# Depthwise convolution in 32 by 32 tiles ahead of the keys' scaling, with its norm beside the second softmax

### Which function is being tuned?

```python
def conv_group(val, gate, conv_w, conv_b, ln_g, ln_b):
    u = val * sigmoid(gate)                     # (1, 256, 512)
    dw = depthwise_causal_conv(u, conv_w) + conv_b      # conv_w: (31, 512)
    return silu(layer_norm(dw, ln_g, ln_b))
def mla_group(...):
    q = rope(rms_norm(q, q_norm)); k = rope(rms_norm(k, k_norm))   # 8 heads of 96
    p = softmax(mask(q @ k.T * 96 ** -0.5))     # two blocks of 128 queries
    return p @ v
mod = silu(c) @ w_ada + b_ada                   # 1024 x 6144: shifts, scales, gates
mixed = concat([y_conv, y_attn]) @ w_out        # 1024 x 1024
x = x + g_a * mixed
# then a mixture of 32 experts, and the second block
```

### What does the change do?

Each tap of a chunk becomes four matmuls of 32 rows by 32 columns, one for each group of 32 channels; tap k writes the 32 partitions of column group k % 4, so that four partial sums arise for each group of rows, which lie in four banks. ScalarE copies them out (`parts`), and four matmuls with a stacked identity add them up. The 32 by 32 diagonals come ready from memory in one transfer of 2 MB; GpSimd makes none. All four chunks run in one piece before the keys are scaled. The eight groups of `w_ada` are put at single places: one beside each step of the softmaxes and five behind the attention's output. The mean, centring and squares of the convolution move to the second softmax, with centring and scaling on GpSimd. The first two columns of `w_out` come before the last four groups of `w_ada` in the stream, and are split before and among the copies of the attention's output.

```diff
@@ -156,9 +157,10 @@
         columns(key, "w_in", c0, width=width)
     columns("w_q", "w_q_b", 0, 2, HEADS * QK, False)
     columns("w_kv", "w_kv_b", 0, 1, HEADS * 128, False)
-    ada(range(4, 12))
-    for j in range(4):
+    for j, groups in ((0, range(4, 8)), (2, range(8, 12))):
+        ada(groups)
         columns(("out", j), "w_out", j * CW)
+        columns(("out", j + 1), "w_out", (j + 1) * CW)
...
-        CONV_BANK = (6, 6, 0, 0)
+        TAP_BANK = (0, 5, 6, 7)
+        by_slot = {(first_split + s) % N_SPLIT: s for s in range(4)}
+        taps = expert_w[by_slot[1]][:, SLOT:].rearrange("p (c k m) -> p c k m", c=KC, m=32)
+        parts = expert_w[by_slot[0]][:, SLOT:].rearrange("p (c r t) -> p c r t", c=KC, r=4)
+        conv_squares = dense_squares[:, KC:2 * KC, :]
...
+                if i == E["ada", 4, 0]:
+                    L.wait_ge(w_used.sem, w_used.at(E["gate23"]))
+                    L.dma_start(expert_w[by_slot[1]][:, SLOT:], a["taps"]).then_inc(
+                        taps_in.sem, taps_in.up("all", 16))
...
-            def conv_taps():
+
+            def conv_chunk(c):
+                if c == 0:
+                    T_.wait_ge(attn.pool.sem, attn.pool.at("pad"))
+                    T_.wait_ge(attn.dve.sem, attn.dve.at(("u", 1)))
+                    T_.wait_ge(attn.act.sem, attn.act.at(("k", 3)))
+                    T_.wait_ge(taps_in.sem, 16)
+                else:
+                    T_.wait_ge(attn.act.sem, attn.act.at(("conv", c - 1)))
                 for k in range(CONV_K):
                     start = PAD - (CONV_K - 1) + k
-                    if k == 0:
-                        T_.wait_ge(attn.pool.sem, attn.pool.at("pad"))
-                        T_.wait_ge(attn.dve.sem, attn.dve.at(("u", 1)))
-                        T_.wait_ge(attn.act.sem, attn.act.at(("k", 3)))
-                    T_.wait_ge(tap_made.sem, tap_made.at(k))
...
-                    last.then_inc(tap_used.sem, tap_used.up(k))
-                    if k % 4 == 0:
-                        g = 4 + k // 4
-                        if g == 4:
-                            T_.wait_ge(attn.dve.sem, attn.dve.at("k_sums"))
-                        else:
-                            ada_columns(g - 1)
-                        ada_group(g, 5)
-                    yield
...
+                    out_at = slice(k % 4 * 32, k % 4 * 32 + 32)
+                    for r in range(4):
+                        at = slice(32 * r, 32 * r + 32)
+                        last = T_.matmul(pair(TAP_BANK[r])[out_at, 1, :], taps[at, c, k, :],
+                                         u_pad[at, c, start:start + T], start=k < 4,
+                                         stop=k + 4 >= CONV_K, skip_group_check=True)
+                last.then_inc(attn.pe.sem, attn.pe.up(("parts", c)))
+
+            def conv_sum(c):
+                T_.wait_ge(attn.act.sem, attn.act.at(("parts", c)))
+                for r in range(4):
+                    last = T_.matmul(pair(0)[32 * r:32 * r + 32, 0, :],
+                                     cst[:, C_STACK:C_STACK + 32], parts[:, c, r, :], start=True,
+                                     stop=True, skip_group_check=True)
+                last.then_inc(attn.pe.sem, attn.pe.up(("conv", c)))
+
+            def next_ada(g):
+                if g > 4:
+                    ada_columns(g - 1)
+                ada_group(g, 5)
 
             T_.wait_ge(attn.act.sem, attn.act.at(("k", 1)))
             T_.matmul(pair(3)[0:QK, 0, :], cst[0:ROPE, C_SHIFT:C_SHIFT + QK], k_rope, start=True,
@@ -681,14 +693,16 @@
                       stop=True).then_inc(attn.pe.sem, attn.pe.up("kr_turned"))
             for t in range(TT):
                 for h in range(HEADS):
-                    c = t * HEADS + h
-                    T_.matmul(bank[5][:, c:c + 1], k_sq[0:NOPE, h, t * P:(t + 1) * P],
+                    c = (TT + t) * HEADS + h
+                    T_.matmul(bank[4][:, c:c + 1], k_sq[0:NOPE, h, t * P:(t + 1) * P],
                               ones[0:NOPE, 0:1], start=True, stop=True)
-                c = TT * HEADS + t
-                last = T_.matmul(bank[5][:, c:c + 1], k_rope_sq[:, t * P:(t + 1) * P],
+                c = 2 * TT * HEADS + t
+                last = T_.matmul(bank[4][:, c:c + 1], k_rope_sq[:, t * P:(t + 1) * P],
                                  ones[0:ROPE, 0:1], start=True, stop=True)
             last.then_inc(attn.pe.sem, attn.pe.up("k_sums"))
-            background(3)
+            for c in range(KC):
+                conv_chunk(c)
+                conv_sum(c)
 
...
+                else:
+                    T_.wait_ge(attn.dve.sem, attn.dve.at(("q_sin", j - 2)))
-                background(1)
...
-                background(6)
+
+            def turn_probabilities(t):
-                    background(4)
+
+            T_.wait_ge(attn.dve.sem, attn.dve.at("scale"))
+            scores(0)
+            T_.wait_ge(attn.act.sem, attn.act.at(("conv", KC - 1)))
+            next_ada(4)
+            turn_probabilities(0)
+            scores(1)
+            next_ada(5)
+            next_ada(6)
+            for c in range(KC):
+                last = T_.matmul(pair(6)[:, 0, :], ones[:, :], conv[:, c, :], start=c == 0,
+                                 stop=c == KC - 1)
+            last.then_inc(mix.pe.sem, mix.pe.up("mean"))
+            turn_probabilities(1)
 
 
             T_.wait_ge(attn.act.sem, attn.act.at(("p", 2, 1)))
@@ -742,16 +770,19 @@
                     last = T_.matmul(dst[:, P:T], v1, pt[:, 2, h, :], start=False, stop=True,
                                      skip_group_check=True)
                 last.then_inc(attn.pe.sem, attn.pe.up(("y", j)))
-                background(1)
-            background(CONV_K)
+            next_ada(7)
+
+
+            T_.wait_ge(mix.pool.sem, mix.pool.at(("conv", KC - 1)))
+            for t in range(TT):
+                last = T_.matmul(bank[6][:, t:t + 1], conv_squares[:, 0, t * P:(t + 1) * P],
+                                 ones[:, 0:1], start=True, stop=True)
+            last.then_inc(mix.pe.sem, mix.pe.up(("conv", "sum")))
+            next_ada(8)
+            spread_root(mix, "conv", 6)
+            for g in range(9, 12):
+                next_ada(g)
             ada_columns(11)
...
-            two_column_products(("out", 0), ("out", 1), 1, 2, wait_y, (4, 5, 6, 7, 0, 1, 2, 3),
-                                conv_norm)
+            two_column_products(("out", 0), ("out", 1), 1, 2, wait_y, (4, 5, 6, 7, 0, 1, 2, 3))
...
+            def copy_parts(c):
+                S.wait_ge(attn.pe.sem, attn.pe.at(("parts", c)))
+                for r in range(4):
+                    done = S.activation(parts[:, c, r, :], pair(TAP_BANK[r])[:, 1, :], ACT.Copy)
+                done.then_inc(attn.act.sem, attn.act.up(("parts", c)))
+
+            def copy_conv(c):
+                S.wait_ge(attn.pe.sem, attn.pe.at(("conv", c)))
+                S.activation(conv[:, c, :], pair(0)[:, 0, :], ACT.Identity,
+                             bias=col("conv_b", c)).then_inc(attn.act.sem,
+                                                             attn.act.up(("conv", c)))
...
+
+            copy_ada(4, 5)
+            exponentials(0, s0)
+            copy_probabilities(0)
+            exponentials(1, s1)
+            copy_ada(5, 5)
+            copy_ada(6, 5)
+            for c in range(KC):
+                S.wait_ge(mix.pool.sem, mix.pool.at(("centred", c)))
+                S.activation(conv_squares[:, c, :], conv[:, c, :], ACT.Square).then_inc(
+                    mix.act.sem, mix.act.up(("conv", "sq", c)))
+            copy_probabilities(1)
+            splits(E["out", 0])
             for j in range(HEADS // 2):
                 S.wait_ge(attn.dve.sem, attn.dve.at(("y", j)))
                 hi(attn, "y_hi", KC + j, normed[:, KC + j, :])
-                background(1)
-            background(CONV_K)
-            ahead(("out", 0))
+            copy_ada(7, 5)
+            splits(E["out", 1])
+            root(mix, "conv")
+            copy_ada(8, 5)
             for c in range(KC):
-                S.wait_ge(mix.dve.sem, mix.dve.at(("centred", c)))
-                if c == 0:
-                    S.wait_ge(attn.pe.sem, attn.pe.at(("k_spread", HEADS // 2 - 1)))
-                square(mix, conv, c, KC, "conv")
-            root(mix, "conv")
-            for c in range(KC):
-                S.wait_ge(mix.dve.sem, mix.dve.at(("scaled", c)))
-                S.activation(conv[:, c, :], conv[:, c, :], ACT.Silu,
-                             bias=col("conv_ln_b", c)).then_inc(mix.act.sem,
-                                                                mix.act.up(("silu", c)))
+                S.wait_ge(mix.pool.sem, mix.pool.at(("scaled", c)))
+                S.activation(conv[:, c, :], conv[:, c, :], ACT.Silu, bias=col("conv_ln_b", c),
+                             scale=col("conv_ln_g", c)).then_inc(mix.act.sem,
```

(147 more changed lines are left out.)

10 lines of the change are left out of this document (removed).

### Where does the old version spend its time?

The page is one execution under the profiler, slowest core; times in us unless marked ns, Lnnn a source line. Parts: engine busy times, 40 slices in busy tenths (PEclk is TensorE's granted clock), DMA queues, the critical chain, the costliest instruction groups (busy, mean ns, idle before and its releaser), DMA issues.

```text
span 1616.4 us, 21211 instructions
## 1 busy us (share of the span) xinstructions
PE 1476.8 (91%) x8602; PEld 1175.0 (73%) x8602; DVE 933.1 (58%) x1429; ACT 672.4 (42%) x973; POOL 125.6 (8%) x142
## 2 busy tenths in 40 slices
PE   5798987799999989999996699999799998999995
PEld 2775767444444448888896688888788888888885
DVE  2524234522322147886675778876678866788663
ACT  2430224121111136555535545555355555555542
POOL 1003311000000110000000010001010003100001
PEclk7888988899999999999999799999999999999997
DMA  7412535499999034555642145545435554355520
GB/s 287 195 52 104 203 119 224 186 411 421 421 420 411 2 157 169 196 195 194 256 157 78 39 169 191 196 174 204 157 128 199 189 197 188 120 199 190 196 110 27
DMA packets 45429, 312.38 MB, mean 193 GB/s; under 512 B 6995, under 2 KB 7124, under 8 KB 8468
## 3 DMA queue, kind: packets, MB, share of 16 engines
q1 hardware_dynamic: 42320, 305.02, 48.4%
q10 hardware_dynamic: 1476, 4.59, 0.7%
q0 software_dynamic: 1536, 1.42, 0.3%
HBM read 335.13 MB, written 1.05 MB: 208 GB/s over the span
## 4 chain that ended last, share of the span: by engine, by line
PE 72%; ACT 9%; DVE 9%; issue 8%; DMA 1%; POOL 1%; ACTq 0%; POOLq 0%; DVEq 0%
PE psum L462 21%; PE psum L463 11%; PE psum L845 9%; ACT w_hi L1130 5%; PE psum L881 4%; PE psum L435 4%; PE psum L436 3%; PE psum L437 3%; PE psum L648 3%; PE psum L821 2%; PE psum L894 2%; DVE w_lo L1561 2%; ACT hid L1370 2%; PE psum L532 1%; PE psum L1021 1%
## 5 line engine op out<-in xcount | busy, mean ns | idle before, releaser
L462 PE MATMUL psum<-a_both,w_hi 128*128 128x512 f32 x1408 | 497.8, 398 | 8.1 <-DVE a_both L1608 8.1
L1561 DVE TENSOR_TENSOR w_lo<-raw,w_hi 128x2048 fp32r<-128x2048 f32 x168 | 381.8, 2286 | 135.2 <-ACT w_hi L1130 135.2
L463 PE MATMUL psum<-a_both,w_lo 128*128 128x256 f32 x1408 | 395.7, 281 | 0.0
L1130 ACT ACTIVATE w_hi<-raw 128x2048 fp32r<-128x2048 f32 x168 | 316.6, 1900 | 47.7 <-PE psum L437 45.7
L462 PEld LDWEIGHTS psum<-a_both,w_hi 128*128 128x128 f32 x1408 | 265.3, 188 | 71.1 <-issue 9.1
L463 PEld LDWEIGHTS psum<-a_both,w_lo 128*128 128x128 f32 x1408 | 267.3, 190 | 0.1
L462 PE MATMUL psum<-h_all,w_hi 128*128 128x512 f32 x704 | 244.8, 391 | 2.1 <-DVE h_all L2062 2.1
L435 PE MATMUL psum<-a_both,w_hi 128*128 128x256 f32 (+1 forms) x560 | 167.6, 299 | 53.8 <-issue 20.8
L463 PE MATMUL psum<-h_all,w_lo 128*128 128x256 f32 x704 | 198.5, 282 | 0.0
L436 PE MATMUL psum<-a_both,w_hi 128*128 128x256 f32 (+1 forms) x560 | 165.5, 295 | 0.0
L437 PE MATMUL psum<-a_both,w_lo 128*128 128x256 f32 (+1 forms) x560 | 165.2, 295 | 0.0
(11 more groups left out here) (336 smaller groups left out, 1670.7 us busy)
## 6 DMA issues: line engine op xcount, KB each, us to landing
raw<-in_stream SPq DMA_DIRECT2D x191, 1024.0 KB, 4.8
expert_w<-in_experts SPq DMA_DIRECT2D x96, 1024.0 KB, 12.2
arena<-in_bands ACTq DMA_DIRECT2D x1, 3840.0 KB, 13.2
arena<-in_x SPq DMA_DIRECT2D x1, 1024.0 KB, 6.0
out<-arena SPq DMA_DIRECT2D x2, 512.0 KB, 2.6
raw<-in_stream SPq DMA_DIRECT2D x1, 768.0 KB, 6.3
raw<-in_stream SPq DMA_DIRECT2D x1, 640.0 KB, 7.6
arena<-in_window_means POOLq DMA_DIRECT2D x1, 544.0 KB, 4.1
```

The lines of the kernel that those rows point to most:

```text
L462: T_.matmul(bank[b][:, :], wh, x, start=first, stop=False, skip_group_check=True)
L463: return T_.matmul(bank[b][:, 0:T], wl, x[:, 0:T], start=False, stop=last, skip_group_check=True)
L1130: S.activation(w_hi[n % N_SPLIT][:, 0:size], raw[i % N_RAW][:, 0:size], ACT.Copy).then_inc(hi_made.sem, hi_made.up(i))
L1561: V.tensor_tensor(w_lo[n][:, 0:size], raw[i % N_RAW][:, 0:size], w_hi[n][:, 0:size].bitcast(F32), ALU.subtract).then_inc(lo_made.sem, lo_m ...
```

### What were the times without the change?

| | |
|---|---|
| median of 3 runs | 1612.41 us (1611.44 to 1616.75) |
| profiled execution | 1617.86 us, span 1616.4 us |
| TensorE matmuls | 1476.8 us busy, 91% of the span |
| VectorE / ScalarE / GpSimd | 933.1 / 672.4 / 125.6 us busy |
| chain that ended last | TensorE 72%, ScalarE 9%, VectorE 9%, issue 8% |
| mean granted TensorE clock | 0.951 |

### What happened to the run time?

Change in run time: +0.56%.

The changed kernel takes 1624.94 us (median of 5 runs, 1621.01 to 1628.83) where the kernel before takes 1612.41 us: a ratio of 1.0056, interval 1.0036 to 1.0076. It is slower by about 9 us by that ratio, where 6 us of gain were forecast. The ratio is not that of these two medians (1.0078): with two later executions the kernel before went from 1610.81 to 1621.29 us, with a mean of 1614.5, and beside the experiments its medians were 1616.52 (26 executions) and 1615.28 us (17). So the times of the experiments are to be compared by their ratios and not with 1612.41 us. The profiled executions have spans of 1623.3 and 1616.4 us.

What follows compares the result with a forecast made beforehand. TensorE was taken to bound 118 to 224 us; 118 + 25 + 11 + 62 ends the output at 216 instead of 224, less 2 us lost behind it, 6 us gained: 1606.5 us, range 1595 to 1624.

Steps and rivals of the forecast that it cites:

- The convolution itself: Four chunks in one piece from 118 us: 992 small records at 0.025 us, 25 us, plus 11 us of ScalarE's copies.
- The serial path through keys and softmaxes: After the convolution: VectorE 32.7 us, exponentials 8.5 + 3.0, 18 allowed for scores, transposes and products; 62 us, ending at 216.
- the tail: Behind the attention's output: five w_ada groups at 2.6 us replace the norm and late split (4.41 us); 2 us lost.
- the strongest way to the other side: Small records cost like four side by side, TensorE's clock stays lower through softmaxes: stage grows over 20 us; slower given 0.28.

### Why was the prediction wrong?

**The main cause of the slowdown is where the work that used to run beside the taps was put.** Before, the eight groups of w_ada and the taps filled TensorE between the softmax steps. Now two placements each cost 0.7% of the time, 11 to 12 us by the ratios and 7 to 10 us in the traces at the start of the router's logits. The convolution's mean was made behind two groups of w_ada, and five groups stood behind the attention's output. Either one, set right alone, turned the changed kernel from 0.56% slower to 0.16 or 0.18% faster than before; with both set right it was 0.68% faster (1606.7 us, ratio 0.9932, interval 0.9912 to 0.9953). Each ratio is to executions of the kernel before that were timed beside the run, with medians of 1616.52 us for the moves and 1615.28 us for the matmuls put into the waits.

1. **The convolution's mean behind two groups of w_ada.** VectorE takes the mean in its order ahead of the reciprocal of the second softmax, and TensorE makes it behind groups that wait for a copy by ScalarE, which stands behind all exponentials. So the softmax waited for a value that it doesn't need. With the four matmuls of the mean moved ahead of the groups, the reciprocal started 7.4 us sooner, the attention's output ended 9.9 us sooner, part of that by a higher granted clock in its last products (1.00 in place of 0.56), and the kernel took 1613.99 us (ratio 0.9984).
2. **Five groups of w_ada behind the attention's output.** They made the product with `w_out` wait 33.0 us behind the output, against 13.4 before. With all groups put ahead of the output the wait was 13.2 us; 12.9 us of that gain of 19.8 went back ahead of the output, and the kernel took 1613.35 us (ratio 0.9982).

**The convolution itself: right.** The forecast was 25 us for 992 small records and 11 us for the copies between the chunks. It took 34.9 us in all, from 118.1 to 153.0; a record takes 0.0253 us at the full clock, and a chunk's copy, sum and second copy 2.4 us. Two of the four chunks ran at a mean granted clock of 0.68 and 0.75 and took 7.0 and 6.8 us in place of 5.9 and 5.7. A tap fell from 1.78 to 0.8 us. The small tiles are no loss.

**The serial path through keys and softmaxes: nearly right, by an allowance that hid the wait.** I allowed 62 us from the convolution's end to the output's end; it took 65.8. My sum held no term for the mean, although the change puts it between the exponentials and the reciprocal. Without that wait the path takes 55.4 us (153.5 to 208.9), so the allowance was 7 us too long and the wait cost 10 us. The output ended at 218.8 us where 216 was forecast and 224.8 measured before (the forecast reckoned with 224). That this came near was luck.

**The step that failed: the tail.** The forecast took 2 us as lost between the output and the product with `w_out`; it was 19.6 us to the product (33.0 against 13.4) and 11.2 us to the logits (58.0 us from the output, 46.8 before). It is less to the logits, since the product itself took 24.9 us in place of 33.3, no longer cut in two by the convolution's norm. I set five groups at 2.6 us each, a price read from a stretch at the full clock (1.0 in the trace of before), against the norm and the late split. In the emptied tail the granted clock was 0.64 to 0.69, a group with its columns and its copy took up to 6.0 us, and the second of the five had 6.35 us of a transfer in its chain. I had named that lower clock only in the strongest way to the other side, for the softmaxes, and not in the sum.

**What holds the tail.** Not the transfers alone: with those of the last four groups cut to 32 KB (the groups computed from what lay in the buffers) the product started no sooner (34.8 us behind the output, ratio 1.0042). Not the clock alone: with matmuls put into the waits the clock rose to 0.86, the chain showed one transfer of 10.9 us, and nothing was won (34.9 us, 1.0041), though 3.1 us of that are the matmuls put in, so this run doesn't part the two limits cleanly. With both, the distance fell to 28.6 us in spite of 10.8 us of filler, and the ratio to 1.0009 (0.9991 to 1.0027). In the changed kernel the buffers of the last groups come free only as earlier groups and the splits of `w_out` are done, so 10 transfers of 1 MB start behind the output while the stream had little to do before it (67 GB/s from 118 to 224 us, 363 GB/s from 224 to 252).

**The Trainium skill on the clock.** The Trainium skill, in "TensorE: Matmul & The Clock Gate", section "What's actually happening", gives two clock levels, 1.2 and 2.4 GHz, set by how busy the array has been. The trace agrees: 16 records of a group took 1.85 us in full stretches and 3.6 us in the emptied tail, and the filler brought 1.85 back.

**The Trainium skill on the shared port.** The Trainium skill, in "SBUF — State Buffer", section "SBUF: two separate sides", says that VectorE and GpSimd share one pair of ports, which a GpSimd instruction, or one of VectorE in a two-port mode or with two inputs from SBUF, holds to its end while the other waits. The doubled scaling fits: 694 ns each while GpSimd centred the convolution, 350 ns with GpSimd at rest. No run shows in which mode VectorE ran the scaling, and that the port is the reason was not tested by itself.

**What stays open.** The stage explains +5.2 us of a difference that the timed runs put at 9 us (6 to 12) and the two spans at 6.9. From the down product of the first FFN to the last store, the same work took 886.0 us in one trace and 887.8 in the other, a drift that no experiment was aimed at. It bears on the two moves as well: from the logits to the end of the span the unchanged work took 1346.5 us in the changed kernel, 1345.9 with the mean moved, 1343.0 with the groups moved, 1342.1 with both, and 1344.9 before. So up to 4.4 us of what the moves gained lies behind the stage, without a cause that a run shows. The changed kernel itself was not timed again beside the moves: each move is set against it by way of its ratio to the kernel before.

### What carries over to other kernels?

Work that fills an engine between the steps of a latency chain is free only there: when the filler shrinks, place what is left by what each step of the chain waits for, in every engine's own order, since an engine waits in order even for a value that the next step doesn't use. Price what moves into an emptied stretch at the clock that the traces show for such a stretch (here 0.64), and ask where its transfers can start. Two limits of like length can hide each other: taking one away may show nothing, so take both away before calling either harmless.

### What did the runs show of the hardware?

- 32 by 32 tiles in f32: 992 records of 256 columns at 0.0253 us each at the full clock, where 128 by 128 records took 0.222 us. A tap of 128 channels needs 8 records in place of 2, and takes 0.20 us in place of 0.44.
- VectorE's scaling of 128x256 f32 by a column took 348 to 350 ns with GpSimd idle and 694 ns while GpSimd subtracted and added pairs of tiles: 2.8 us more for eight of them.
- From 219 to 252 us TensorE was busy for 27.6 of 33 us, with 32-column matmuls and waits between them, at a granted clock of 0.69. With 128 by 128 matmuls in the waits the granted clock of that stretch was 0.86 with full transfers and 0.98 with small ones.
- With w_ada's groups and the transfers of the stream in it, the block of 992 small records had 7.2 us of issue in its chain, in stops of up to 2.75 us, against 0.9 us without them. The cause is not shown.
